# Expert weights in other slots, the next layer's loads issued after tile 8, and the place matrices turned behind tile 10

### What is the reference?

```python
for l in range(DEPTH):                       # DEPTH = 2
    xn = rmsnorm(x, g_mix_norm[l])
    z = xn @ w_in[l]                         # 1024 x 4512, the next layer's first product
    ...                                      # three mixers, gates, w_out
    x = x + mix
    xn = rmsnorm(x, g_ffn_norm[l])
    combine = ...                            # per row: 2 of 16 experts with a weight
    for e in range(16):
        h = silu(xn @ w_exp_gate[l, e]) * (xn @ w_exp_up[l, e])      # 1024 x 256 each
        out = out + combine[..., e:e + 1] * (h @ w_exp_down[l, e])   # 256 x 1024
    x = x + out
```

### What was edited?

The last five experts take other slots. SyncE's loop over the tiles ends one tile earlier, and all four first chunks of the next layer's w_in and then its small loads are issued in one go when tile 8's down product is done; before, chunk 0 and the small loads followed the down product of tile 9, chunks 1 and 2 the last gate and up product, and chunk 3 the last down product. The place matrices are turned behind the down product of tile 10, not ahead of the last gate and up product; their sample columns go to bank 6 and are copied first, behind the scaled rows of tile 10, and the last down product waits for that copy. The order of ScalarE's copies changes with it.

```diff
--- before.py
+++ after.py
@@ -56,7 +56,7 @@
 TAIL = NT - 2
 SHARED = 3
 WS = 6
-SLOT = [0, 1, 2, 4, 3, 5, 0, 1, 2, 4, 3, 5, 1, 0, 2, 3]
+SLOT = [0, 1, 2, 4, 3, 5, 0, 1, 2, 4, 3, 1, 5, 4, 3, 0]
 AT_HAND = 6
 SPARE_SLOT = 3
 PIECES = [[(0, 0, 96, 0), (1, 96, 32, 0)], [(1, 0, 64, 32), (2, 64, 64, 0)], [(2, 0, 32, 64), (3, 32, 96, 0)]]
@@ -554,6 +554,7 @@
         ys_wr = sem("ys_wr", 16 * (TILES - 2))
         gath = [sem(f"gath{t}", 32) for t in range(NTILE)]
         cb_1 = sem("cb_1", 2 * 4)
+        place_tail = sem("place_tail", 1)
         cmb_mm = sem("cmb_mm", 1 + NTILE)
         y_hi = (h_two[0], 11, 7)
         y_out = sem("y_out")
@@ -800,7 +801,7 @@
                     load_gate_up(l, e, SLOT[e])
                     load_down(l, e, SLOT[e])
 
-                for j in range(NT - 2):
+                for j in range(NT - 3):
                     sp.wait_ge(gu_mm[0], at(gu_mm, l, j + 1))
                     stand(sp)
                     for e in range(AT_HAND, NE):
@@ -812,19 +813,16 @@
                         for e in range(AT_HAND, NE):
                             if freed_by(e) == j - 1:
                                 load_down(l, e, SLOT[e])
+                sp.wait_ge(dn_mm[0], at(dn_mm, l, NT - 3))
+                stand(sp)
+                for e in range(AT_HAND, NE):
+                    if freed_by(e) == NT - 4:
+                        load_down(l, e, SLOT[e])
                 if l + 1 < DEPTH:
-                    sp.wait_ge(dn_mm[0], at(dn_mm, l, NT - 2))
-                    stand(sp)
                     mix_gain(l + 1)
-                    first_cols(l + 1, 0)
+                    for c in range(4):
+                        first_cols(l + 1, c)
                     small_loads(l + 1)
-                    sp.wait_ge(gu_mm[0], at(gu_mm, l, NT))
-                    stand(sp)
-                    first_cols(l + 1, 1)
-                    first_cols(l + 1, 2)
-                    sp.wait_ge(dn_mm[0], at(dn_mm, l, NT))
-                    stand(sp)
-                    first_cols(l + 1, 3)
                 spares = spares_in_use(sp, l)
                 with sp.If(spares > 0):
                     with sp.Fori(0, SPARE) as it:
@@ -962,6 +960,7 @@
             def combined(l, i, t, banks_, shares=()):
 
                 m = TM[t]
+                pe.wait_ge(y_hi[0], at(y_hi, l, 2))
                 pe.wait_ge(y_lo[0], at(y_lo, l, i + 1))
                 stand(pe)
                 for a in range(2):
@@ -1604,11 +1603,11 @@
 
                     pe.wait_ge(xg_up[0], at(xg_up, l, NT))
                     pe.wait_ge(xg_dn[0], at(xg_dn, l, NT))
-                    pe.wait_ge(yo_ev[0], at(yo_ev, l, NT - 3))
+                    pe.wait_ge(yo_ev[0], at(yo_ev, l, NT - 2))
                     for i in range(2):
                         for t in range(4):
                             mm(bank(i, P, P, P * t), hot[i][:, t, :], ident_h[:, :], start=(t == 0), stop=(t == 3), skip_group_check=True)
-                        ins = mm(bank(4, DEC, P, DEC * i), hot[i][:, 4, :], ident_h[:, 0:DEC], start=(i == 0), stop=(i == 1), skip_group_check=True)
+                        ins = mm(bank(6, DEC, P, DEC * i), hot[i][:, 4, :], ident_h[:, 0:DEC], start=(i == 0), stop=(i == 1), skip_group_check=True)
                     ins.then_inc(cmb_mm[0], 1)
 
                 busy(6, 1)
@@ -1623,8 +1622,6 @@
                 row_numbers(3, 7, 6)
                 busy(6, 1)
                 for j in range(NT):
-                    if j == NT - 1:
-                        places()
                     gate_up_tile(j)
                     if j:
                         turn_act(j - 1, (j - 1) % 2)
@@ -1632,12 +1629,12 @@
                         row_numbers(j + 3, 2 + (j - 1) % 2, 504)
                     if j + 1 < NT:
                         turn_rows(j + 1, (j + 1) % 2)
-                    if j == NT - 1:
-                        pe.wait_ge(y_hi[0], at(y_hi, l, 1))
                     if j:
                         down_tile(j - 1)
+                places()
                 spares = spares_in_use(pe, l)
                 turn_act(NT - 1, 1)
+                pe.wait_ge(place_tail[0], at(place_tail, l, 1))
                 down_tile(NT - 1)
                 with pe.If(spares > 0):
                     pe.wait_ge(y_lo[0], at(y_lo, l, 2))
@@ -2195,8 +2192,8 @@
                 def places_out():
 
                     act.wait_ge(cmb_mm[0], at(cmb_mm, l, 1))
-                    f(place[:, :, 0:SEQ], ps[:, 0:2, :], ACT.Copy)
-                    f(place[:, :, SEQ:T], ps[:, 4, 0:2 * DEC].rearrange("p (i n) -> p i n", i=2), ACT.Copy).then_inc(y_hi[0], 1)
+                    f(place[:, :, SEQ:T], ps[:, 6, 0:2 * DEC].rearrange("p (i n) -> p i n", i=2), ACT.Copy).then_inc(place_tail[0], 1)
+                    f(place[:, :, 0:SEQ], ps[:, 0:2, :], ACT.Copy).then_inc(y_hi[0], 1)
 
                 def rows_up(i, halves_):
 
@@ -2211,8 +2208,6 @@
                 act.wait_ge(rt_mm[0], at(rt_mm, l, LG_DONE[NTILE - 1]))
                 rows_high(0, 0)
                 for j in range(NT):
-                    if j == NT - 1:
-                        places_out()
                     gate(j, j % 2)
                     if j + 1 < NT:
                         rows_high(j + 1, (j + 1) % 2)
@@ -2226,6 +2221,7 @@
                 spares = spares_in_use(act, l)
                 with act.If(spares > 0):
                     rows_up(0, (0,))
+                    places_out()
                     rows_up(1, (0, 1))
                     with act.Fori(0, SPARE) as it:
                         n = spare(it)
@@ -2942,7 +2939,7 @@
 
                     n = len(halves_)
                     for a in halves_:
-                        dve.wait_ge(y_hi[0], at(y_hi, l, 2 + 2 * i if n == 1 else 3 + a))
+                        dve.wait_ge(y_hi[0], at(y_hi, l, 1 if n == 1 else 3 + a))
                         cols_ = slice(1024 // n * a, 1024 // n * (a + 1))
                         ins = v_.scalar_tensor_tensor(out=y_low[i][:, cols_].rearrange("p (b n) -> p b n", b=2 // n),
                                                       in0=ps[:, 4 + 2 * i + a:4 + 2 * i + a + 2 // n, :], scalar=w_slot[:, i:i + 1],
```

### Where does the old version spend its time?

How to read it: one execution, slowest core, us unless ns; L and a number is a source line. 1 busy time by engine, 2 the same in 40 slices (tenths; PEclk the granted TensorE clock), 3 DMA queues, 4 the chain that set the end, 5 groups by cost and what they waited for, 6 DMA issues and landing times.

```text
span 1324.9 us, 22302 instructions
## 1 busy us (share of the span) xinstructions
PE 1241.4 (94%) x8794; PEld 911.1 (69%) x8794; DVE 726.3 (55%) x1286; ACT 573.1 (43%) x1080; POOL 242.1 (18%) x191
## 2 busy tenths in 40 slices
PE   7998998899999989999679989988999999899998
PEld 5786765899998753333267867658999987533333
DVE  4646757776667342232275467577766673422325
ACT  5337856654455221112244378566554552211121
POOL 0310030333340001000423000303333400000002
PEclk9999999999999999999979999999999999999999
DMA  8235030123325459996912200301332254599965
GB/s 264 87 116 179 3 127 1 41 90 120 96 73 216 179 209 419 419 420 249 295 69 65 84 7 2 127 1 40 96 120 90 72 223 179 214 419 419 419 245 203
DMA packets 91102, 221.76 MB, mean 167 GB/s; under 512 B 16251, under 2 KB 60309, under 8 KB 77974
## 3 DMA queue, kind: packets, MB, share of 16 engines
q1 hardware_dynamic: 81126, 179.42, 36.8%
q0 software_dynamic: 6848, 30.02, 6.2%
q10 hardware_dynamic: 3024, 10.90, 2.0%
HBM read 195.95 MB, written 31.17 MB: 171 GB/s over the span
## 4 chain that ended last, share of the span: by engine, by line
PE 81%; DVE 5%; ACT 5%; DMA 3%; issue 3%; SPq 1%; POOL 0%; ACTq 0%; DVEq 0%; PEldq 0%; POOLq 0%
PE ps L1555 12%; PE ps L1366 6%; PE ps L1579 6%; PE ps L1365 6%; PE ps L1367 6%; PE ps L998 4%; PE ps L1000 4%; PE ps L999 3%; PE ps L1343 3%; PE ps L1419 2%; PE ps L1421 2%; PE ps L1420 2%; PE ps L1199 2%; PE ps L1046 2%; PE ps L1037 2%
## 5 line engine op out<-in xcount | busy, mean ns | idle before, releaser
L1555 PE MATMUL ps<-ew,xT 128*32 128x512 f32 x1536 | 169.4, 592 | 2.0 <-DVE xT L2959 2.0
L1555 PEld LDWEIGHTS ps<-ew,xT 128*32 128x32 f32 x1536 | 51.8, 110 | 112.8 <-issue 112.7
L1365 PE MATMUL ps<-big_r,work_r 128*128 128x272 f32 x384 | 111.4, 290 | 0.0
L1367 PE MATMUL ps<-big_r,wr_r 128*128 128x272 f32 x384 | 111.1, 289 | 0.0
L2318 DVE TENSOR_TENSOR wr_r<-wr,work_r 128x512 fp32r<-128x512 f32 (+4 forms) x134 | 97.5, 755 | 24.7 <-ACT work_r L1703 21.9
L1579 PE MATMUL ps<-ew,pool_out 128*32 128x512 f32 x768 | 87.4, 595 | 3.7 <-issue 1.9
L871 POOL TENSOR_TENSOR gate_m<-wr 128x512 f32<-128x512 f32 x24 | 33.9, 1412 | 250.2 <-PE ps L1367 249.8
L999 PE MATMUL ps<-x_ybr_r,work_r 128*128 128x272 f32 x256 | 74.2, 290 | 0.0
L2182 ACT ACTIVATE acts<-ps 128x256 f32<-128x256 f32 x24 | 9.2, 384 | 148.5 <-PE ps L1555 148.5
L1365 PEld LDWEIGHTS ps<-big_r,work_r 128*128 128x128 f32 x384 | 73.3, 191 | 0.0
L1367 PEld LDWEIGHTS ps<-big_r,wr_r 128*128 128x128 f32 x384 | 73.0, 190 | 0.0
(11 more groups left out here) (421 smaller groups left out, 3384.6 us busy)
## 6 DMA issues: line engine op xcount, KB each, us to landing
wr<-in_w_in SPq DMA_DIRECT2D x64, 512.0 KB, 4.8
ew<-in_w_exp_gate SPq DMA_DIRECT2D x32, 1024.0 KB, 15.3
ew<-in_w_exp_up SPq DMA_DIRECT2D x32, 1024.0 KB, 17.6
ew<-in_w_exp_down SPq DMA_DIRECT2D x32, 1024.0 KB, 18.8
rows_d<-yo_a ACTq DMA_DIRECT2D x20, 512.0 KB, 8.5
wr<-in_w_out SPq DMA_DIRECT2D x16, 512.0 KB, 4.7
rows_d<-in_zeros POOLq DMA_DIRECT2D x13, 512.0 KB, 11.4
xres_d<-x_keep SPq DMA_DIRECT2D x2, 2048.0 KB, 7.7
```

Source lines behind the costliest of these rows:

```text
L1365: mm(bank(b, HALF), hi, x_hi, start=(k == 0 and name in ("A11", "A12", "S1")), stop=False, skip_group_check=True)
L1367: ins = mm(bank(b, HALF), lo, x_hi, start=False, stop=(k == 3), skip_group_check=True)
L1555: ins = mm(ps[lo:lo + w, 2 + s, :], xT[s][:, k, lo:lo + w], gu_w[i][:, :, k, :], start=(k == 0), stop=(k == DC - 1), skip_group_check=True)
```

### How long did it take before?

| | |
|---|---|
| Time, median of 3 runs | 1325.29 us (1325.06 to 1326.69) |
| The profiled execution's own time | 1326.83 us |
| Its span in the trace | 1324.9 us |
| TensorE, matmuls | 1241.4 us busy, 94% of the span |
| VectorE | 726.3 us, 55% |
| ScalarE | 573.1 us, 43% |
| GpSimd | 242.1 us, 18% |
| Mean granted TensorE clock | 0.983 |
| DMA | 221.76 MB, 167 GB/s over the span |

### Faster or slower?

Change in run time: -1.0%.

| | before | changed |
|---|---|---|
| Time, median of 5 runs | 1325.29 us (1324.65 to 1326.69) | 1311.31 us (1310.87 to 1315.3) |
| Ratio | | 0.9898, 95% interval 0.9884 to 0.9912 |
| The profiled execution's own time | 1326.83 us | 1315.3 us |
| Its span | 1324.9 us | 1313.2 us |
| Mean granted TensorE clock | 0.983 | 0.989 |

The changed kernel is 14.0 us faster, by its interval 11.7 to 15.4 us (1325.29 times one minus either bound). The profiled execution was the slowest of its five, so the two traces differ by 11.7 us only.

The account below looks back on a forecast made before the run. The prediction took the border's wait for w_in chunk 1, queued behind the small loads, as what ends last. 1325.3 less 16 us gain plus 2 us costs gave 1311.3; it predicted 1311.0 us, range 1307 to 1318.

Parts of the forecast that it names:

- 16 us of gain between the layers: At the layers' border: first rows turned 13.5 us earlier plus about 2.5 us of half clock given back, once.
- The cause: Between the layers, TensorE's 14.7 us idleness comes from w_in chunk 1, issued only at 643.44 behind the small loads.
- The first rows turned 13.5 us earlier: At the second layer's start, TensorE turns the first rows near 656.5 instead of 670.01.
- The way from the x sum to the turned rows: At the border, from VectorE's add of the expert sum to TensorE's turning: 6.7 us, kept from the old profile.
- The x sum itself: At the border, VectorE adds the expert sum to x at about 650 instead of 663.3.
- Hardly any idleness behind the filler: At the border, TensorE goes on to the first rows almost without the 14.7 us idleness before.
- 2.5 us of half clock given back: After the old border wait TensorE ran 6.5 us at clock 0.50; without the long gap about 2.5 us return.
- 2 us of costs in the tiles: Expert tiles, both layers: 0.5 us a layer for later place matrices and 0.5 us a layer for expert 13's weights.
- The move of the place matrices: At each layer's end, the last down product waits for ScalarE's copy, costing about 0.5 us a layer.
- Expert 13's weights: Gate and up weights issued about 17 us before tile 9 needs them; 0.5 us a layer allowed for waiting.
- The sum: Whole kernel: 1325.3 less 16 us of border gain plus 2 us of tile costs gives 1311.3; 1311.0 us predicted.
- The way to a slower kernel: Expert 13 and 14 issues each stall TensorE some 5 us, both layers; over 20 us lost, near 1330; slower given 0.05.

### Why the prediction came close: the right cause, and errors in its terms that cancelled by luck

The forecast was 1311.0 us: 16 us of gain between the layers, less 2 us of costs in the expert tiles. Measured was 1311.31 us. The border, below, is the stretch of TensorE from the first layer's first product with a place matrix to the second layer's transposes of the pooling history.

- **The cause.** The forecast said that the border waited for chunk 1 of w_in, stuck behind the small loads in SyncE's list. This holds and is the main cause of the outcome. With the new slots and place matrices kept and only the loads issued at the old points, the kernel took 1326.52 us, the time of before (ratio 1.0008), and ScalarE waited 15.4 us for the chunk. With the old slots kept and only the small loads moved behind the chunks, it took 1314.31 us (0.9912, interval 0.9880 to 0.9943), which isn't to be told from the changed kernel's 0.9898 (0.9884 to 0.9912). With all loads issued early but the small ones ahead of chunk 1, ScalarE waited 2.7 us for it and the kernel took 1315.33 us (0.9921).
- **The first rows turned 13.5 us earlier.** Too small by 2 us: they were turned 24.9 us behind the first product with a place matrix before (645.15 to 670.01) and 9.2 us after (642.89 to 652.04): 15.7 us. The way from the x sum to the turned rows was taken over at 6.7 us; it measured 5.4 us (646.62 to 652.04), since before two of VectorE's sums on it took 2.24 and 2.02 us with GpSimd at work at the same time, and now they take 1.28 and 1.29 us. The x sum itself came 3.7 us behind the first product with a place matrix, and some 5 us were forecast.
- **Hardly any idleness behind the filler (the work that TensorE does while it has no rows), and 2.5 us of half clock given back.** This step failed. TensorE did go straight from the filler to the first rows, but GpSimd's sums for the sample rows now fall beside VectorE's sums for the third tile of rows, which take 3.44 and 2.02 us. TensorE waits 4.1 us for that tile, and its clock is at half again for 6.8 us. The forecast looked at the first tile only. The border became 11.6 us shorter in one trace of the changed kernel (86.5 to 74.8) and 12.9 us in another (73.6), and not 16. In the first, 15.7 us at the first rows less the wait of 4.1 us is all of the 11.6: the clock gave nothing back. In the second, where the half clock lasted about 3 us, the same sum leaves 1.2 us for it. Without GpSimd's sums (left out of the computation) the wait was 1.2 us, the clock stayed full and the border was 69.2 us, 17.2 us shorter than before: the 16 us were there, and by this one trace 4.3 to 5.6 us were lost to the overlap. Its first rows came 15.8 us earlier; less the wait of 1.2 us that leaves 2.6 us, an estimate by subtraction of what the full clock is worth, near the 2.5 us of the forecast. In whole time that run (1309.15 us, interval of the ratio 0.9856 to 0.9918) can't be told from the changed kernel. Holding GpSimd's sums back by a tile took the wait for the third tile down to 1.2 us, but made one of 1.5 us at the next and took 1311.60 us beside 1311.95: the overlap has to leave the chain of tiles, not move along it.
- **2 us of costs in the tiles.** These didn't come, in either layer: from the first gate and up product to the first product with a place matrix a layer took 146.6 us before and 146.4 and 146.5 us in the changed kernel. The move of the place matrices was given 0.5 us a layer; from the last gate and up product of the first layer to the first use of a place matrix it took 17.8 us and not 18.1. Expert 13's weights were given 0.5 us a layer; the up half took 16.4 us to land, came 0.5 us before its product, and TensorE didn't wait. The margin is that thin. One cost of 0.7 us stands elsewhere: from VectorE's last sum to the end of the kernel it was 2.4 us before and with only the small loads moved, and 3.1 us or more in all traces with the new slots and place matrices. Its cause is open.
- **The sum.** Its terms add up to 1311.3, and 1311.0 was given. A border gain 3 to 4 us too large and costs of 2 us that weren't there pull in opposite directions, and that the total came out within 0.3 us of the median is luck. The medians differ by 14.0 us, the borders in the traces by 11.6 and 12.9 us. With an interval of 11.7 to 15.4 us and executions of one kernel that differ by 4 us, nothing more can be placed.
- **The way to a slower kernel,** stalls of 5 us for the experts 13 and 14 in both layers, didn't come: in the changed kernel's tiles TensorE waits for no weight load, in either layer.

The Trainium skill, SBUF — State Buffer, Who interferes with whom, says that a VectorE instruction with two inputs in SBUF contends with a GpSimd instruction that reads SBUF, and that whichever issued first makes the other wait. The traces agree: the sums that read two SBUF tiles went from 1.28 to 3.44 us, and the x sum with one input in PSUM (L2301) stayed at 1.22 us at 662.58, with GpSimd at work beside it. The order of issue shows too: the sum of 3.44 us began at 656.97, 1.1 us behind a GpSimd addition, and ended at 660.41, 1.1 us behind that addition's end; a scaling of two SBUF tiles that VectorE began at 655.77, just ahead of that addition, took 1.28 us.

### What carries over to other kernels?

Read a load's issue time beside its landing time: a list of small loads on the same issuing engine holds back the large one behind it, and putting them last is a one-line change that can be tried before any memory is laid out anew: here it alone took 1314.31 us, and the three changes together, at 1311.31 us, are not shown to be faster. When a wait is taken away, go on along the chain for several tiles, to the next engine that was late too, and ask which work of other engines now falls beside it. Two errors of a sum can cancel, so check each term against the trace even when the total is right.

### What did the runs show of the hardware?

- The list of 19 small loads, at most 256 KB each, kept SyncE issuing for 15 us before (628.5 to 643.3) and for 20 us in the changed kernel (622.4 to 642.4). One of 1 KB (`g_q_lora`) took 3.2 us of it before, 5.8 us in the changed kernel and 7.6 us with the small loads last.
- During TensorE's wait of 4.1 us its clock fell to half, for 6.8 us in one trace of the changed kernel (665.9 to 672.7) and for about 3 us in the other; in the border's wait of 14.7 us before it fell at 660 and stayed at half until 677. With the small loads between chunks 0 and 1, two waits of 2.2 us were each followed by some 3 us at half clock (0.50 from 658 to 660.5 and from 671 to 674); with them last, one of 2.5 us was too, and one of 2.25 us, at 670, wasn't (1.00 from 666 to 676). So the length of a wait alone doesn't tell what the clock does.
- Executions of one kernel differ by 4 us and more (1310.87 to 1315.3 for the changed kernel, 1320.92 to 1328.45 for the one before), so differences of 1 or 2 us between kernels of this study were read from the traces' stretches, and not from whole times.
